# Making the first two v-pass operands during the last u-pass step, ahead of the rotary tables

## The edit

During the last four u steps, which are taken out of the loops, VectorE runs `peer_dve(0)` and `peer_dve(1)` after the split of the last u-pass slot, and ScalarE puts `peer_act(0)` and `peer_act(1)` ahead of the two Gelus of step 63. The weight splits of v steps 2 and 3 no longer belong to these calls: they stand around the rotary tables, which follow. The Gelu and the scaling of the gathered rows come after them. The gathered sums move from the first two v steps into the loop, and the last four of them into the last two v steps. TensorE's and SyncE's programs are not touched.

```diff
--- before.py
+++ after.py
@@ -756,7 +756,7 @@
                         for g in range(2):
                             spread_copy(4 * q + 2 * m + g, i)
                     unit_store(W_FIRST + q, i)
-            with act.Fori(0, (PEER_STEPS - W_END) // 4) as i:
+            with act.Fori(0, (PEER_STEPS - W_END) // 4 - 1) as i:
                 for q in range(4):
                     split_hi(act, C_PEER + W_END + 2 + q, CHUNK, i, 4)
                     for m in range(2):
@@ -765,7 +765,7 @@
 
             def peer_act(s0, i=0, has_split=True):
 
-                if has_split:
+                if has_split and s0 >= 2:
                     split_hi(act, C_V + s0 + 2, CHUNK, i, 4)
                 for m in range(2):
                     act.wait_ge(s_e["wa"], 2 * s0 + m + 1 + 8 * i)
@@ -773,11 +773,18 @@
                         act.wait_ge(s_e["o"], s0 - 1 + 4 * i)
                     act.activation(waH[s0 % 2][m][:, :], wa[m], ACT.Copy).then_inc(s_e["hi"], 1)
 
+            for s in range(PEER_STEPS - 4, PEER_STEPS):
+                split_hi(act, C_PEER + s + 2)
+                for m in range(2):
+                    if s == PEER_STEPS - 1:
+                        peer_act(m)
+                    unit_gelu(s, m)
+                unit_store(s)
+            split_hi(act, C_V + 2)
+            rope_tables(2, lambda q: rope_d[:, q, :])
+            split_hi(act, C_V + 3)
             act.wait_ge(s_g["used"], ROUNDS)
             act.activation(row_act[:, :], row_act[:, :], ACT.Gelu).then_inc(s_g["gelu"], 1)
-            rope_tables(2, lambda q: rope_d[:, q, :])
-            peer_act(0)
-            peer_act(1)
             with act.Fori(0, PEER_STEPS // 4 - 1) as i:
                 for q in range(4):
                     peer_act(2 + q, i)
@@ -1316,14 +1323,19 @@
                     for r in range(ROUNDS_W // 4):
                         row_dot(ROUNDS_A + ROUNDS_W // 4 * q + r, i, ROUNDS_W)
             chain.n = n0 + 16 * ((W_END - W_FIRST) // 4 - 1)
-            with dve.Fori(0, (PEER_STEPS - W_END) // 4) as i:
+            with dve.Fori(0, (PEER_STEPS - W_END) // 4 - 1) as i:
                 for q in range(4):
                     split_lo(dve, C_PEER + W_END + 2 + q, CHUNK, i, 4)
                     for r in range(ROUNDS_C * q // 4, ROUNDS_C * (q + 1) // 4):
                         row_dot(ROUNDS_A + ROUNDS_W * (W_END - W_FIRST) // 4 + r, i, ROUNDS_C)
+            for q in range(4):
+                split_lo(dve, C_V - 2 + q)
+                for r in range(ROUNDS - ROUNDS_C + ROUNDS_C * q // 3, ROUNDS - ROUNDS_C + ROUNDS_C * (q + 1) // 3):
+                    if q < 3:
+                        row_dot(r)
 
             def peer_dve(s0, i=0, has_split=True):
-                if has_split:
+                if has_split and s0 >= 2:
                     split_lo(dve, C_V + s0 + 2, CHUNK, i, 4)
                 par = (s0 // 2) % 2
                 dve.wait_ge(s_e[f"wg{par}"], 16 * (s0 // 4 + 1) + 16 * i)
@@ -1341,25 +1353,27 @@
 
             dve.wait_ge(ld_const, 80)
             dve.wait_ge(s_w["prod"], TD // 4)
+
+            peer_dve(0)
+            peer_dve(1)
+            split_lo(dve, C_V + 2)
             rope_tables(2, lambda q: rope_d[:, q, :], posi[:, :], col("inv64"), col("sign64"), (7, 8))
-
+            split_lo(dve, C_V + 3)
             dve.wait_ge(s_g["gelu"], 1)
             chain(dve.tensor_tensor(row_act[:, :], row_act[:, :], row_gate[:, :], ALU.mult))
             chain(dve.memset(tok[:, :], 0.0))
             if SLOT_GROUPS == 2:
                 chain(dve.tensor_tensor(both, tab[:, IDENT, 0:SP], tab[:, IDENT, SP:P], ALU.add))
 
-            for s in range(2):
-                peer_dve(s)
-                for r in range(ROUNDS_V // 2):
-                    row_sum(ROUNDS_V // 2 * s + r)
             with dve.Fori(0, PEER_STEPS // 4 - 1) as i:
                 for q in range(4):
                     peer_dve(2 + q, i)
                     for r in range(ROUNDS_V // 4):
-                        row_sum(ROUNDS_V + ROUNDS_V // 4 * q + r, i, ROUNDS_V)
+                        row_sum(ROUNDS_V // 4 * q + r, i, ROUNDS_V)
             for s in range(PEER_STEPS - 2, PEER_STEPS):
                 peer_dve(s, has_split=s + 2 < PEER_STEPS)
+                for r in range(ROUNDS_V // 2):
+                    row_sum(ROUNDS - ROUNDS_V + (s - PEER_STEPS + 2) * ROUNDS_V // 2 + r)
             for k in range(3):
                 split_lo_at(dve, C_POOL + k)
             gain12 = gain1
```

## The program it belongs to

```python
u = expert_u[ib]
a = jax.nn.gelu(jnp.einsum('thkd,td->thk', u, xb).astype(jnp.float32), approximate=False)
w = (gb * a).astype(expert_v.dtype)
return jnp.einsum('thk,thkd->td', w, expert_v[ib])
```

## The kernel as it stood

| | before |
|---|---|
| median of 3 runs | 3169.75 us (3168.92 to 3169.84) |
| profiled execution's own time | 3167.25 us |
| its span | 3165.4 us |
| PE busy | 2895.0 us (91%) |
| DVE busy | 2151.4 us (68%) |
| ACT busy | 997.2 us (32%) |
| PE in the chain that ended last | 87% |
| DVE in that chain | 8% |

### One profiled run, no edit

How to read it: one execution, slowest core, us unless ns; L and a number is a source line. 1 busy time by engine, 2 the same in 40 slices (tenths; PEclk the granted TensorE clock), 3 DMA queues, 4 the chain that set the end, 5 groups by cost and what they waited for, 6 DMA issues and landing times.

```text
span 3165.4 us, 38541 instructions
## 1 busy us (share of the span) xinstructions
PE 2895.0 (91%) x13692; PEld 2407.7 (76%) x13692; DVE 2151.4 (68%) x3418; ACT 997.2 (32%) x1284; POOL 165.5 (5%) x147
## 2 busy tenths in 40 slices
PE   3966788999999999899999999499999987999997
PEld 2653456899999999889999998288886763588885
DVE  5457747987788882466556655878887556387886
ACT  3211434333344433333333333222223236232222
POOL 0000100000111110010100010000000000100000
PEclk7986899999999999999999999799999999899998
DMA  5225001244677775677777774023332210122231
GB/s 204 87 78 191 30 27 69 91 168 167 225 270 272 269 269 194 208 264 256 263 263 252 253 261 161 14 87 99 99 99 84 83 54 1 47 80 89 97 99 53
DMA packets 148933, 465.12 MB, mean 147 GB/s; under 512 B 9712, under 2 KB 83824, under 8 KB 116848
## 3 DMA queue, kind: packets, MB, share of 16 engines
q1 hardware_dynamic: 117888, 335.01, 31.0%
q0 software_dynamic: 18432, 67.12, 6.1%
q10 hardware_dynamic: 12528, 61.87, 4.8%
HBM read 403.14 MB, written 60.82 MB: 147 GB/s over the span
## 4 chain that ended last, share of the span: by engine, by line
PE 87%; DVE 8%; ACT 2%; DMA 1%; issue 1%; POOL 0%; SPq 0%; ACTq 0%; DVEq 0%
PE ps L343 25%; PE ps L347 25%; PE ps L346 25%; PE ps L1876 3%; PE ps L1627 2%; PE ps L2058 1%; DVE sb_stats L1551 1%; DMA sb_stage<-w_ada_l 1%; DVE sb_ada_sum L1055 1%; PE ps L1810 1%; PE ps L1644 1%; DMA sb_xT<-x_l 1%; PE ps L1844 0%; PE ps L2085 0%; PE ps L1949 0%
## 5 line engine op out<-in xcount | busy, mean ns | idle before, releaser
L343 PE MATMUL ps<-sb_hL,sb_wH 128*128 128x512 f32 (+1 forms) x2256 | 877.4, 389 | 75.5 <-DVE sb_hL L1405 32.6
L313 DVE TENSOR_TENSOR sb_wL<-sb_stage,sb_wH 128x2048 fp32r<-128x2048 f32 (+2 forms) x257 | 539.4, 2100 | 479.7 <-ACT sb_wH L308 479.1
L347 PE MATMUL ps<-sb_hH,sb_wH 128*128 128x512 f32 (+1 forms) x2256 | 857.9, 380 | 0.0
L346 PE MATMUL ps<-sb_hH,sb_wL 128*128 128x512 f32 (+1 forms) x2256 | 857.4, 380 | 0.0
L308 ACT ACTIVATE sb_wH<-sb_stage 128x2048 fp32r<-128x2048 f32 (+2 forms) x257 | 447.1, 1757 | 330.7 <-PE ps L343 272.6
L343 PEld LDWEIGHTS ps<-sb_hL,sb_wH 128*128 128x128 f32 x2256 | 426.0, 189 | 152.5 <-issue 70.7
L346 PEld LDWEIGHTS ps<-sb_hH,sb_wL 128*128 128x128 f32 x2256 | 426.4, 189 | 67.9 <-issue 5.8
L347 PEld LDWEIGHTS ps<-sb_hH,sb_wH 128*128 128x128 f32 x2256 | 425.6, 189 | 66.5
L343 PE MATMUL ps<-sb_waL,sb_wH 128*128 128x448 f32 x1024 | 372.7, 364 | 13.9 <-issue 13.9
L347 PE MATMUL ps<-sb_waH,sb_wH 128*128 128x448 f32 x1024 | 371.8, 363 | 0.0
L346 PE MATMUL ps<-sb_waH,sb_wL 128*128 128x448 f32 x1024 | 369.4, 361 | 0.0
(11 more groups left out here) (334 smaller groups left out, 3290.1 us busy)
## 6 DMA issues: line engine op xcount, KB each, us to landing
sb_stage<-u_l SPq DMA_DIRECT2D x64, 1024.0 KB, 4.8
sb_stage<-v_l SPq DMA_DIRECT2D x64, 1024.0 KB, 9.0
sb_stage<-up_l SPq DMA_DIRECT2D x44, 1024.0 KB, 6.1
g_scratch<-sb_ga ACTq DMA_DIRECT2D x64, 448.0 KB, 4.5
w_scratch<-sb_wst ACTq DMA_DIRECT2D x14, 2048.0 KB, 8.7
sb_wg<-w_scratch SPq DMA_DIRECT2D x32, 896.0 KB, 6.7
sb_scr<-g_scratch SPq DMA_DIRECT2D x64, 448.0 KB
sb_stage<-down_l SPq DMA_DIRECT2D x44, 512.0 KB, 3.4
```

Of the source, the lines that this page charges most:

```text
L313: dve.tensor_tensor(wL[k % SLOTS][:, 0:n], stage[k % STAGES][:, 0:n], wH[k % SLOTS][:, 0:n], ALU.subtract).then_inc(w_split, 1)
L343: m = pe.matmul(dst, lh, rl, start=first, stop=False)
L346: pe.matmul(dst, ll, rh, start=False, stop=False)
L347: return pe.matmul(dst, lh, rh, start=False, stop=last)
```

## Expected

At the pass boundary TensorE was taken to be bound by VectorE's order of work. Step 2 beginning 9.1 us earlier, less 2.0 for the clock, gave 7.1 us of gain: 3162.5 us, range 3159.5 to 3165.5.

## Timing with the edit

About level: a run takes 0.26% less time than it did.

| | after |
|---|---|
| median of 8 runs | 3160.97 us (3157.45 to 3163.32) |
| before, 8 runs beside them | 3169.80 us (3166.00 to 3172.18) |
| ratio after to before | 0.9974, 95% interval 0.9964 to 0.9984 |
| profiled execution's own time | 3161.4 us |
| its span | 3159.6 us |

The kernel is 8.8 us faster by the medians, and by 5 to 11 us within the interval. Of the 5.8 us between the two profiled spans, 2.05 have nothing to do with the change: the last Gelu of the u pass starts at 1333.33 after and at 1335.38 before, and the same difference is there already at a copy of the query stage, long before the boundary, at 507.69 and 509.75.

The account below looks back on a forecast made before the run.

Parts of the forecast that it names:

- The operands of v steps 0 and 1 are ready near the end of the u pass: Pass boundary: operands ready near 1335, the 13.9 us gap goes, both steps run at full clock until 1354.5.
- The displaced work makes a stall of 7 us before step 2: Before v step 2: TensorE stalls 7 us; step 2 begins at 1361.5 instead of 1370.6, 9.1 us gained.
- The chain of which it is the end: VectorE before v step 2: chunk 2 split 1340.9, tables 1351.5, chunk 3 split 1355.3, gate scaling 1357, operands 1361.5.
- The stall costs the clock again: Behind the new stall before v step 2: TensorE's clock falls as in the old gap, costing the same 2 us.
- The moved sums fit beside steps of 9.6 us: In the v pass: the moved gathered sums should fit beside 9.6 us steps.
- The strongest way to no gain: Behind the last Gelu store: chunk 4 or step 2's Gelu block lands 7 us late, ending at 3169.5; chance within 0.2%: 0.28.
- no clock loss: At v step 2: the alternative forecast if the stall does not lower the clock, 3160.6 us.

Follow-up runs that it names:

- second trace: The changed kernel run once more with no edit, for another trace: median 3161.32 us against 3168.69 for the kernel before beside it, ratio 0.9976.

## Looking back

### Why the kernel became faster by this much, and where the prediction missed

The main cause: the v pass's first two steps no longer wait for the rotary tables, and two steps of 9.6 us on TensorE now cover most of that work. Before, TensorE stood idle for 13.9 us at the pass boundary, and the step behind it ran partly at half clock and took 11.6 us. After, it stands idle for 6.8 us two steps later, and the step behind that takes 12.4 us where the next ones take 9.6. Taken from the last Gelu of the u pass, the third v step (step 2, counted from 0) begins 9.2 us earlier and the fourth 6.4 us. With the tables left out, 0.2 us of stall is left, and the v pass takes 614.7 us, 15.6 less than before: that was the price of the old order, and the changed kernel pays 9.7 to 11.1 us of it still.

Point by point, the prediction said:

- The operands of v steps 0 and 1 are ready near the end of the u pass, so that the gap of 13.9 us goes. So it was: their low parts end at 1331.2 and 1333.6, the u pass ends at 1333.2, and TensorE runs on without a gap for two steps of 9.6 us.
- The displaced work makes a stall of 7 us before step 2, which still begins 9.1 us earlier. It measured 6.8 and 9.2 us, the same in both traces of the changed kernel. The chain of which it is the end was sound as well: the split of chunk 2, the tables, the split of chunk 3, the gate scaling and the operands of step 2 ended 26.0 us after the u pass, where 26.2 had been worked out. That the tables set it is shown by the kernel without them, which has 0.2 us of stall there.
- The stall costs the clock again, about 2 us. The mechanism held and its size was too small: the granted clock was 0.50 of full speed, so 1.2 GHz in place of 2.4, for the first 5.7 us or so of step 2, which took 12.4 us, 2.8 more than 9.6. The old stall, twice as long, had cost the step behind it 2.0. With 28 small matmuls put into the stall, the clock stayed at 1.00 and the step took 9.7 us, with much the same transfers beside it. The Trainium skill, in "TensorE: Matmul & The Clock Gate", section "What's actually happening", puts it that the throttled state is the default and activity releases it. The trace agrees: the clock was at 0.50 behind the empty stall, came back to 1.00 while matmuls ran, and stayed there through the filled one.
- The moved sums fit beside steps of 9.6 us. This step failed in part: the prediction put nothing for them. Their arithmetic fits, 1.28 us each, but each sum waits for a gather that is started only when its buffer is free, and on VectorE a waiting sum stands ahead of the next step's operands. In one trace of the changed kernel a sum waited 5.6 us, the operands of the last step came 1.6 us late, and 4.5 of the 6.4 us remained at the end of the pass. In its second trace the sums waited 4.2 and 1.1 us, TensorE not over 0.2 us, and 5.9 us remained. With the four sums moved to the front of the v pass the wait was not there, but nor was it in two of the kernels that kept them at the end (the one without the tables and the one with 28 filling matmuls). In the measured times it can't be seen: 0.9977 of before with the sums in front, 0.9974 and 0.9976 with them at the end.
- The strongest way to no gain, transfers that land late behind the last Gelu store, did not come about. It becomes the next limit once the tables are gone: without them, step 2's low part ended 0.1 us after step 1, held up by the loads of chunks 3 and 4. In the changed kernel chunk 4 (the weights of step 4, split ahead of step 2's operands) was not needed until 18.5 us after the last Gelu, and without the tables it had landed by 12.1.

Predicted were 7.1 us of gain, 3162.5 us; measured were 8.8 us, 3160.97, and in a second session 7.4. The traces account for 4.5 and 5.9 us at the end of the v pass: 9.2 for the third step's start, less 2.8 for the clock and less 1.9 and 0.5 up to the end of the pass. So the parts left less than was predicted and the measured time showed more, and that the total came so near is in part luck. The measured 3160.97 is even nearer to the 3160.6 that was given for no clock loss, though the loss was there. The median gains are larger than the traced ones by 1.5 us and more; they carry intervals of about 3 us either way, and in the six traces of kernels whose programs are alike up to there, the last Gelu of the u pass starts anywhere between 1333.3 and 1337.3 us. Where the rest lies, if it isn't scatter, stays open.

### What to carry to other kernels

When work that nobody needs soon stands ahead of the first operands of a pass, making the operands first moves the wait by as many steps as are covered, and it shrinks only by the time that those steps give: here 19.2 us of TensorE's steps covered a chain of 26, so 6.8 us of it came back as a stall. Write out the whole displaced chain up to the next operand that it delays, and charge a clock loss for a stall as long as those here (6.6 to 13.9 us). Work that waits for a transfer, put ahead of operands on an in-order engine, lends its wait to whoever needs them, even where its own time fits.

### What the runs showed of the hardware

- While TensorE ran 28 matmuls of 64 columns, some 225 ns each with their weight loads, the granted clock stayed at 1.00 through 6.4 us without other work; the next step then ran at full speed from its first matmul.
- The step behind a stall took 12.4 us in both traces of the changed kernel, where the stall was 6.8 us; 11.2 with the sums in front, where it was 6.6; and 11.6 in the kernel before, where it was 13.9. Without a loss of clock a step took 9.6 to 9.7. So the loss had no fixed price here, and the longest stall did not cost most.
- Changing ScalarE's function table to that of Gelu, behind a copy, cost 1.29 us, from the load's start at 1350.32 to the Gelu's at 1351.61; the copy ahead of it had ended at 1350.30. The Trainium skill, in "ScalarE: Activation LUTs", section "What ACT_TABLE_LOAD costs", has 1283 ns for the load, and the trace agrees with 1.28 us; it adds a drain of about 1380 ns to every switch, of which this trace shows nothing.
